# Five moves of order around the matrix products of two transformer blocks in fp32

## The diff under test

It does five things. (1) In the window attention ScalarE copies the transposed probabilities of an earlier unit (PT) ahead of the exponential of a later one, and the copies dqZ and dkT come one half later. (2) The transposes of the mixers' outputs are spread over steps -4 to 5 around the first half of w_out, in place of 0 to 5, with the banks of `mix_bank`; WT and z2 move in memory for it. (3) The last x1 block is done one half later in the first FFN body. (4) The second output matrix takes three chunks of block 0, three of block 1, and then the last chunk of each; the layer norm's sums of blocks 0 and 1 move with it, and lnG and lnB are loaded behind the first two residual blocks. (5) The last transpose of the attention's output comes one step later (85 to 86). The diff, without the allocation of `z2`, and with repeated twins of ScalarE and VectorE cut:

```diff
-    WT = at("WT", R0 + 18 * KB, [P, NH, P])
+    WT = [at("WT0", R0 + 20 * KB, [P, 4, P]), at("WT1", R0 + 14 * KB, [P, 4, P])]
...
-    OT_AT = [(61, 64), (69, 72), (77, 79), (84, 85)]
+    OT_AT = [(61, 64), (69, 72), (77, 79), (84, 86)]
...
+    MIX_TR = [-4, -2, 0, 0, 2, 3, 4, 5]
+    def mix_bank(n):
+        return (6, 6, 6, 7, 6, 7, 6, 7)[n]
...
+    OUT2 = [(0, 0), (0, 1), (0, 2), (1, 0), (1, 1), (1, 2), (0, 3), (1, 3)] + [(b, cc) for b in (2, 3) for cc in range(4)]
+    OUT2_LAST = [6, 7, 11, 15]
...
@@ gpsimd @@
-        pool.dma_start(lnG[:, :], spread(A["ln_gain_2"][0], D)).then_inc(ln_in, 16)
-        pool.dma_start(lnB[:, :], spread(A["ln_bias_2"][0], D)).then_inc(ln_in, 16)
         for b in range(FB):
+            if b == 2:
+                pool.dma_start(lnG[:, :], spread(A["ln_gain_2"][0], D)).then_inc(ln_in, 16)
+                pool.dma_start(lnB[:, :], spread(A["ln_bias_2"][0], D)).then_inc(ln_in, 16)
@@ scalar, mix_at(p) @@
+            u = p - U0 - 5
+            if 0 <= u < NU:
+                act.wait_ge(p_T, u + 1)
+                if u >= 4:
+                    act.wait_ge(nsa_pv, u // 2 - 1)
+                act.activation(PT[:, u // 2 % 2, u % 2, :], bank[6][:, 0:384], ACT.Copy).then_inc(pT_out, 1)
             u = p - U0 - 2
             if 0 <= u < NU:
                 act.wait_ge(s_max, u + 1)
...
-            u = p - U0 - 5
-            if 0 <= u < NU:
...
             for n in range(4):
-                if p == U0 + 19 + 2 * (n // 2):
+                if p == U0 + 20 + 2 * (n // 2):
                     act.wait_ge(d_T, n + 1)
...
+        def mix_hi(h):
+            for n in range(8):
+                if h == MIX_TR[n] + (2 if n < 2 else 1):
+                    tr_act(act, TB["mix"] + n, part(T2aH, MIX[n // 2][0], n % 2), (mix_bank(n),))
...
                 split_hi(act, "ffn", h // 2, h % 2, i=f)
-                if first and h == 1:
+                if first and h == 2:
                     x1_squares(FB - 1)
@@ vector @@
                 split_lo(dve, "ffn", h // 2, h % 2, i=f)
-                if first and h == 0:
+                if first and h == 1:
                     x1_block(FB - 1)
-                if first and h == 2:
+                if first and h == 3:
                     dve.wait_ge(x1_sq, FB)
...
-                if b and h == (6 if b < FB - 1 else 3):
-                    ln_block("out2", X3, xr3, xr3_in, b - 1, 4)
+            for b in range(FB - 1):
+                if p == (16, 19, 27)[b]:
+                    ln_block("out2", X3, xr3, xr3_in, b, OUT2_LAST[b])
@@ tensor @@
+        def mix_tr(h):
+            for n in range(8):
+                if h == MIX_TR[n]:
+                    if n in (1, 2):
+                        pe.wait_ge(tb_done, TB["mix"] + n)
+                    if n == 3:
+                        pe.wait_ge(d_o, 2)
+                    if n > 3:
+                        pe.wait_ge(tb_done, TB["mix"] + n - 1)
+                    pe.wait_ge(mixed_ready, n + 1)
+                    src = MIX[n // 2][1][:, n % 2, :]
+                    for a in range(4):
+                        m = pe.transpose(bank[mix_bank(n)][:, a * P:(a + 1) * P], src[:, a * P:(a + 1) * P], ident)
+                    m.then_inc(tb_full, 1)
...
-                    for n in ((0, 1), (2, 3), (4,), (5,), (6,), (7,), (), ())[h]:
...
+                    mix_tr(h)
                     if h % 2 == 0:
                         pe.wait_ge(tb_done, TB["mix"] + h + 2)
...
-        for b in range(FB):
-            for h in range(8):
-                if b == 0 and h in (0, 4, 6):
-                    pe.wait_ge(tb_done, TB["in2"] + max(h, 2) + 2)
...
+        for c, (b, cc) in enumerate(OUT2):
+            if b == FB - 1 and cc >= 2:
+                continue
+            for hf in range(2):
+                if hf == 0 and b == 0 and cc != 1:
+                    pe.wait_ge(tb_done, TB["in2"] + (4, None, 6, 8)[cc])
+                products(pe, "out2", c, hf, T2cH, T2cL, 4 * cc, BLK["out2"] + b, W, cc == 0 and hf == 0, cc == 3 and hf == 1)
+                in2_at(80 + 2 * c + hf)
```

More of the change, by code:

```diff
@@ L157, in two_blocks @@
     z1 = at("z1", PJ + 4 * KB, [P, J, W])
-    z2 = at("z2", R0 + 14 * KB, [P, J, W])
+    z2 = at("z2", R0 + 16 * KB, [P, J, W])
     cwB = at("cwB", MS + 8 * KB, [P, 3, W])
@@ L558, in _ @@
         for c in range(16):
-            load(sp, "out2", c, [(0, W, chunk(A["attn_w_out_2"][0], c % 4, c // 4 * W))])
+            b, cc = OUT2[c]
+            load(sp, "out2", c, [(0, W, chunk(A["attn_w_out_2"][0], cc, b * W))])
         with sp.Fori(0, RH // 2) as i:
@@ L758, in mix_at @@
                     act.wait_ge(w_T, n + 1)
-                    act.activation(WT[:, 4 * n:4 * n + 4, :], bank[4 + n].rearrange("p (h t) -> p h t", h=4), ACT.Copy).then_inc(wT_out, 1)
+                    act.activation(WT[n][:, :, :], bank[4 + n].rearrange("p (h t) -> p h t", h=4), ACT.Copy).then_inc(wT_out, 1)
             if p == 27:
@@ L876, in _ @@
             mix_at(p)
+            mix_hi(p - 8 * NB1)
         def x1_squares(b):
@@ L892, in _ @@
                         out1_block(NB1 - 1)
-                    if 1 <= h < 7:
-                        for n in ((0, 1), (2, 3), (4,), (5,), (6,), (7,))[h - 1]:
-                            tr_act(act, TB["mix"] + n, part(T2aH, MIX[n // 2][0], n % 2), (6, 7), n)
+                    mix_hi(h)
                     if h == 3:
@@ L1016, in _ @@
             in2_at(p)
-        for b in range(FB):
-            for h in range(8):
-                split_hi(act, "out2", 4 * b + h // 2, h % 2)
-                in2_at(80 + 8 * b + h)
+        for p in range(32):
+            split_hi(act, "out2", p // 2, p % 2)
+            in2_at(80 + p)
         def ln_rstd(L, j):
@@ L1366, in sgu_out, with mix_lo @@
                     ADD, MUL).then_inc(oc_ready, 1)
+        def mix_lo(h):
+            for n in range(8):
+                if h == MIX_TR[n] + (2 if n < 2 else 1):
+                    tr_dve(dve, TB["mix"] + n, part(T2aH, MIX[n // 2][0], n % 2), part(T2aL, MIX[n // 2][0], n % 2), (mix_bank(n),))
         for kt in range(HALF):
@@ L1386, in _ @@
                 mix_at(8 * b + h)
+                mix_lo(8 * b + h - 8 * NB1)
         def x1_block(b):
@@ L1411, in _ @@
                         mix_norm(2)
-                    if 1 <= h < 7:
-                        for n in ((0, 1), (2, 3), (4,), (5,), (6,), (7,))[h - 1]:
-                            tr_dve(dve, TB["mix"] + n, part(T2aH, MIX[n // 2][0], n % 2), part(T2aL, MIX[n // 2][0], n % 2), (6, 7), n)
+                    mix_lo(h)
                     if h == 2:
@@ L1563, in _, with ln_block @@
             in2_at(p)
-        def ln_block(ph, dst, res, res_in, b, cpb):
+        def ln_block(ph, dst, res, res_in, b, c):
             B = BLK[ph] + b
-            block_done(dve, ph, cpb * b + cpb - 1)
+            block_done(dve, ph, c)
             dve.wait_ge(res_in[b % 2], 16 * (b // 2 + 1))
@@ L1617, in ln_affine @@
             tt(d, d, Bv[:, cs_], ADD).then_inc(ready, 1)
[L1619 to L1622, removed]
-                if b and h == (6 if b < FB - 1 else 3):
-                    ln_block("out2", X3, xr3, xr3_in, b - 1, 4)
+        for p in range(32):
+            split_lo(dve, "out2", p // 2, p % 2)
+            in2_at(80 + p)
+            for b in range(FB - 1):
+                if p == (16, 19, 27)[b]:
+                    ln_block("out2", X3, xr3, xr3_in, b, OUT2_LAST[b])
         def x3_lo(n):
@@ L1817, in _ @@
                 if b and h == 3:
-                    ln_block("out3", X4, xr4, xr4_in, b - 1, 8)
+                    ln_block("out3", X4, xr4, xr4_in, b - 1, 8 * b - 1)
         ln_sum(1, 0)
@@ L2030, in mix_at @@
                 for h in range(NH):
-                    m = mm(bank[4 + h // 4][:, (h % 4) * P:(h % 4 + 1) * P], WT[:, h, :], Cv[:, :, h * HD:(h + 1) * HD], start=True, stop=True)
+                    m = mm(bank[4 + h // 4][:, (h % 4) * P:(h % 4 + 1) * P], WT[h // 4][:, h % 4, :], Cv[:, :, h * HD:(h + 1) * HD], start=True, stop=True)
                     if h % 4 == 3:
                         m.then_inc(sgu_full, 1)
+        def mix_tr(h):
+            for n in range(8):
+                if h == MIX_TR[n]:
[10 more added lines that the diff above has]
+                    m.then_inc(tb_full, 1)
         for p in range(8 * NB1):
@@ L2047, in _ @@
             mix_at(p)
+            mix_tr(p - 8 * NB1)
         def x1_tr(b):
```

## What the kernel has to compute

```python
def first_block(x, ...):
    h = rms_norm(x, norm_mix)
    a, b, c, d = split(h @ w_in)
    mixed = stack([nsa_attention(a), short_conv_mixer(b),
                   spatial_gating_mixer(c), stick_breaking_attention(d)])
    x = x + rms_norm(mixed, group_gain).reshape(B, T, 2048) @ w_out
    h = rms_norm(x, norm_ffn)
    return x + (silu(h @ w_ffn_gate) * (h @ w_ffn_up)) @ w_ffn_down   # d_ff 5632

def second_block(x, ...):
    for i in range(2):           # 0: attention_mixer, 1: retention_mixer
        y = (attention_mixer, retention_mixer)[i](x, ...)   # both end in "@ w_out"
        x = layer_norm(ALPHA * x + y, ln_gain[i], ln_bias[i])
    return x
```

## Baseline

| | before |
|---|---|
| time, median of 3 runs | 2263.67 us (2262.59 to 2264.18) |
| time of the profiled execution, and its span | 2263.47 us, 2261.7 us |
| TensorE busy | 2231.3 us (99%) |
| VectorE, ScalarE busy | 1278.3 us (57%), 1057.1 us (47%) |
| mean granted clock | 0.998 |
| moved over the span | 426.49 MB, mean 189 GB/s |

### One profiled run, no edit

The page is one execution under the profiler, slowest core; times in us unless marked ns, Lnnn a source line. Parts: engine busy times, 40 slices in busy tenths (PEclk is TensorE's granted clock), DMA queues, the critical chain, the costliest instruction groups (busy, mean ns, idle before and its releaser), DMA issues.

```text
span 2261.7 us, 27043 instructions
## 1 busy us (share of the span) xinstructions
PE 2231.3 (99%) x10472; PEld 1859.7 (82%) x10472; DVE 1278.3 (57%) x1577; ACT 1057.1 (47%) x1378; POOL 52.3 (2%) x84
## 2 busy tenths in 40 slices
PE   8999999999999999999999999999999999999998
PEld 6878888888888888888888888878888888888886
DVE  6645665544444454444455655577656565565555
ACT  5545564544444444343344556445444444454433
POOL 2000000000000000010000000000000000000000
PEclk9999999999999999999999999999999999999999
DMA  9533547655555555566565444756555545655753
GB/s 312 194 129 99 193 133 271 218 189 186 181 195 196 188 185 186 191 218 209 205 205 186 149 148 151 251 186 215 182 190 168 186 151 183 200 170 173 260 199 112
DMA packets 224900, 426.49 MB, mean 189 GB/s; under 512 B 8139, under 2 KB 43155, under 8 KB 223792
## 3 DMA queue, kind: packets, MB, share of 16 engines
q1 hardware_dynamic: 217312, 396.59, 52.5%
q0 software_dynamic: 7216, 28.41, 3.8%
q10 hardware_dynamic: 288, 0.34, 0.0%
HBM read 415.85 MB, written 8.40 MB: 188 GB/s over the span
## 4 chain that ended last, share of the span: by engine, by line
PE 97%; ACT 1%; DVE 1%; issue 0%; DMA 0%; SPq 0%; ACTq 0%
PE bank L399 29%; PE bank L401 29%; PE bank L400 29%; PE bank L432 1%; PE bank L413 1%; PE bank L415 1%; PE bank L414 1%; PE bank L2148 1%; PE bank L2130 1%; PE bank L1883 0%; ACT whi L372 0%; DVE wlo L379 0%; PE bank L2252 0%; PE bank L2254 0%; PE bank L2253 0%; PE bank L2137 0%
## 5 line engine op out<-in xcount | busy, mean ns | idle before, releaser
L379 DVE TENSOR_TENSOR wlo<-raw,whi 128x1024 fp32r<-128x1024 f32 x752 | 906.1, 1218 | 764.2 <-ACT whi L372 760.7
L372 ACT ACTIVATE whi<-raw 128x1024 fp32r<-128x1024 f32 x752 | 781.6, 1055 | 653.9 <-PE bank L401 645.5
L399 PE MATMUL bank<-whi,T1H 128*128 128x512 f32 (+1 forms) x2112 | 831.7, 394 | 11.9 <-DVE wlo L379 11.9
L401 PE MATMUL bank<-whi,T1L 128*128 128x512 f32 (+1 forms) x2112 | 821.1, 389 | 0.0
L400 PE MATMUL bank<-wlo,T1H 128*128 128x512 f32 (+1 forms) x2112 | 820.6, 389 | 0.0
L399 PEld LDWEIGHTS bank<-whi,T1H 128*128 128x128 f32 x2112 | 397.7, 188 | 92.2 <-issue 8.9
L401 PEld LDWEIGHTS bank<-whi,T1L 128*128 128x128 f32 x2112 | 397.3, 188 | 82.8
L400 PEld LDWEIGHTS bank<-wlo,T1H 128*128 128x128 f32 x2112 | 397.7, 188 | 78.8
L399 PE MATMUL bank<-whi,T2bH 128*128 128x512 f32 x352 | 137.3, 390 | 0.0
L401 PE MATMUL bank<-whi,T2bL 128*128 128x512 f32 x352 | 137.0, 389 | 0.0
L400 PE MATMUL bank<-wlo,T2bH 128*128 128x512 f32 x352 | 136.9, 389 | 0.0
(11 more groups left out here) (397 smaller groups left out, 1679.5 us busy)
## 6 DMA issues: line engine op xcount, KB each, us to landing
raw<-in_ret_w_in SPq DMA_DIRECT2D x64, 1024.0 KB, 5.1
raw<-in_w_ffn_gate SPq DMA_DIRECT2D x44, 1024.0 KB, 5.2
raw<-in_w_ffn_up SPq DMA_DIRECT2D x44, 1024.0 KB, 5.1
raw<-in_w_ffn_down SPq DMA_DIRECT2D x44, 1024.0 KB, 5.1
raw<-in_attn_w_in SPq DMA_DIRECT2D x40, 1024.0 KB, 5.1
raw<-in_w_in SPq DMA_DIRECT2D x39, 1024.0 KB, 5.0
raw<-in_ret_w_in SPq DMA_DIRECT2D x64, 512.0 KB, 4.5
raw<-in_ret_w_out SPq DMA_DIRECT2D x32, 1024.0 KB, 5.0
```

Source lines behind the costliest of these rows:

```text
L372: eng.activation(hi_[:, s, :, :n], raw[:, c % RAWS, HALF * hf:HALF * (hf + 1), :n], ACT.Copy).then_inc(hi_ready, 1)
L379: eng.tensor_tensor(lo[:, s, :, :n], raw[:, c % RAWS, HALF * hf:HALF * (hf + 1), :n], hi_[:, s, :, :n].bitcast(F32), ALU.subtract).then_in ...
L399: eng.matmul(o, TH[:, kt, xs], hi_[:, s, t, :n], start=first and t == 0, stop=False)
L401: m = eng.matmul(o, TL[:, kt, xs], hi_[:, s, t, :n], start=False, stop=last and t == HALF - 1)
```

## A guess before measuring

The prediction took TensorE to bound the kernel: stalls of 3.39 + 1.93 + 1.76 + 1.06 + 1.41 = 9.55 us, less some 0.5, left 9 us, so 2263.67 - 9.0 = 2254.7 us, between 2252.5 and 2258.0.

## Timing with the edit

About level: a run takes 0.47% less time than it did.

The kernel after takes 2252.51 us (median of 5 runs, 2252.08 to 2253.43), the kernel before 2262.93 us on the same chip (5 runs, 2262.59 to 2264.18): 10.42 us less, a ratio of 0.9953 with a 95% interval of 0.9938 to 0.9968. The forecast gain was 9.0 us, to 2254.7 us; the time lies at the very foot of the stated range (2252.5 to 2258.0).

What follows compares the result with a forecast made beforehand.

Steps and rivals of the forecast that it cites:

- TensorE is the bound, and only its stalls at the touched places can be won: Whole kernel: TensorE busy all 981 us from 424 to 1405 us; moving work gains only its standing time at touched places.
- Every stall goes: Five touched places: TensorE's losses of 3.39, 1.93, 1.76, 1.06 and 1.41 us were all counted as gained.
- the 2.44 alone: Window attention: four dqZ copies (2.44 us) ahead of a whi split cost TensorE, with the dkT copies, 1.93 us.
- The untouched waits stay: Opening and middle norm: the opening 8.9 us and the 1.4 us wait for T1L remain.
- 0.5 us off for short new waits: Scattered transposes: some 0.5 us taken off the gain for short waits and switches they bring, leaving 9 us.
- The sum of 9.55 us: Window attention 3.39 and 1.93, start of w_out 1.76, last x1 block 1.06, second output matrix 1.41 us.
- The time itself, 2254.67 us: Whole kernel: 2263.67 us before less 9.0 us, given as 2254.7 us.
- The strongest way to the other side: TensorE waits for tb_done at early transposes and for the second output matrix's first residual block; some 6 us each, 2267 us.

## Looking back

### Why the prediction was right in kind and short in size

The main cause of the outcome: TensorE bounds the kernel (its matmuls are busy for 99% of the span), and the five moves took away five separate groups of stalls of it, worth 3.47, 2.57, 1.51, 1.35 and 1.67 us by the starts of its matmuls, 10.57 us in all, against 10.42 us by the medians (2262.93 to 2252.51). Each move made alone on the kernel before shifted its stretch by nearly the same amount: 3.43, 2.58, 1.49, 1.38 and 1.67 us, 10.55 in sum. By the medians the five alone gave 3.60, 2.58, 1.21, 1.15 and 2.02 us, 10.56 in sum. By their 95% intervals only the first of these five medians is clear of no change, and they differ from the shifts by up to 0.35 us; that the sums agree so well is in part luck. The sizes rest on the starts, read from one execution of each kernel. The change without its two largest moves was 4.59 us faster than the kernel before.

Point by point, what the prediction said:

- TensorE is the bound, and only its stalls at the touched places can be won: right. Between the five stretches TensorE's starts keep their distances within 0.04 us.
- Every stall goes: right, with one small part given back. The wait for PT goes because its copy now lies inside ScalarE's wait for the next maximum. The copies dqZ and dkT, and the last x1 block, had to wait for TensorE and stood ahead of a split that was ready; now that split comes first, and the waiting work starts no later (with the copies alone moved, ScalarE's wait ahead of dqZ fell from 4.77 to 1.68 us). The stall came of both, this wait and the 2.44 us that the four dqZ copies take; the prediction named the 2.44 alone. The transposes of group A have time to reach T2aL, and three chunks of block 1 cover the last T2cL (whether its transpose needed to come a step later wasn't tried).
- The untouched waits stay (8.9 us at the start, 1.4 for T1L): right.
- 0.5 us off for short new waits: about right as a term. The wait for the normed Cu grew from 0.2 to 0.5 us, and the window at w_out keeps 0.46 us idle. With the spread transposes alone it grew by the same amount, so it belongs to that move. There TensorE ends the products ahead of it 1.78 us sooner than before (334.22 for 336.00 us), but VectorE begins the norm only 1.59 us sooner (333.80 for 335.39).
- The sum of 9.55 us, each of its five terms read as window length less TensorE's busy time: this is the step that failed. The terms stand for the right stalls, but each is too small, since a stall costs more than its idle time. The same places, net of the 0.46 us left, lost 9.09 us of idle time and gave 10.57 us.
- The time itself, 2254.67 us, was 2.16 us too high. Of that 1.42 us is the gain (9.0 forecast, 10.42 measured); the other 0.74 us is no part of the mechanism: the kernel before had a median of 2263.67 us over three runs, and of 2262.93 over five.

| place | idle time that went | shift of TensorE's starts |
|---|---|---|
| PT behind the exponential | 3.39 | 3.47 |
| dqZ and dkT ahead of splits, two stalls | 1.93 | 2.57 |
| first block of w_out | 1.76 - 0.46 = 1.30 | 1.51 |
| last x1 block | 1.06 | 1.35 |
| last transpose at the second output matrix | 1.41 | 1.67 |

The missing part is 0.2 to 0.3 us for each stall at four of the five places. A product is shown as 0.39 us long and yet the next starts 0.227 us after it, so at the stall of the last x1 block, which is a single one, 0.16 us is hidden under the bar of the last matmul; and the second start behind it is 0.11 us late, with 0.05 to 0.07 on the next ones. The busy time of TensorE itself tells the same: it fell by 1.9 us with not one matmul fewer. At PT the extra is small (0.08 us): behind its waits the kernel before came from the transposes of PB to the next product in 0.27 to 0.28 us, where the kernel after takes 0.44 to 0.48 us in those steps and 0.25 us later on. It waits for a split there, though the profile lists no wait: VectorE's split ends at 151.17 us and the product starts at 151.22. At a unit ahead of its first wait the kernel before takes 0.48 us too. So the two first waits for PT had hidden some 0.2 us each that TensorE now spends on the split.

The Trainium skill, "Perfetto Trace Analysis", section "Identifying the Most-Contended Engine", says that the matmul busy share is not a good measure of how close TensorE is to its limit, because matmuls are pipelined, and points to the share of the peak rate reached and to the busy time of the weight loads. This trace agrees as to the matmuls: their busy time fell by 1.9 us with the same matmuls, while that of the weight loads stayed nearly the same (1859.7 and 1860.6 us), so span less weight loads fell by 11.9 us, nearer to the span's 11.0 than the 9.1 of the matmul rows, and on its far side. Starts are closer than either: 10.57 us at the five places, and 0.35 us ahead of the first of them.

The strongest way to the other side, that TensorE would wait for the early transposes or for the residual blocks of the second output matrix, did not come: no such wait stands in the profile after.

### What to carry to other kernels

Where one engine is nearly full, price a stall by the distance between the starts around it, less the usual distance, and follow the starts until they are regular again; idle time between bars understates it when instructions overlap, here by 0.2 to 0.3 us for each stall of 0.25 to 1.7 us at four of the five places. An engine that alternates between feeding the bottleneck and helping something else should do its ready work ahead of work that waits: here a copy that was ready went ahead of an exponential that waited, and splits that were ready ahead of copies and a block that waited. Such gains add up when the stalls are apart: by the starts, each is the same alone and together within 0.1 us.

### What the runs showed of the hardware beside that

TensorE's clock drops once near the start, in the kernel before and in the one after. The kernel before:

```profile
121.07 3.64 PE L1986 MATMUL bank<-small,qZ 128*128 128x15 f32 x32
...
125.68 0.63 PE L400 MATMUL bank<-wlo,T1H 128*128 128x512 f32 x1
126.11 0.63 PE L401 MATMUL bank<-whi,T1L 128*128 128x512 f32 x1
```

The window view of the same kernel gives the clock (the third number from the end):

```profile
124.00:125.00 1.00, 1.00 (x9) 0.95 (x9) 0.25 (x2) 0.00 (x0) 0.00 (x0) 1.00 0.00 0
125.00:126.00 1.00, 1.00 (x5) 0.79 (x4) 0.93 (x6) 0.00 (x0) 0.00 (x0) 0.73 0.00 0
126.00:127.00 1.00, 1.00 (x4) 0.71 (x4) 0.55 (x2) 0.38 (x2) 0.00 (x0) 0.50 0.00 0
```

The granted clock is 0.50, its lower level of 1.2 GHz, and products start every 0.43 us instead of 0.23; eight of them cost some 1.6 us. It had been full (1.00) until then, and what TensorE did just before were 32 matmuls of only 15 columns, during which the profile calls it busy without a break. These alone don't bring the drop: with dqZ and dkT alone, and with the second output matrix alone, the same 32 matmuls start at 121.75 and 121.97 us, and the products behind them go on every 0.23 us. With dqZ and dkT alone the drop came elsewhere, some 1.3 us behind the end of the 2.56 us wait for PT:

```profile
152.89 0.52 PE L1869 MATMUL bank<-cst,PB 128*128 128x128 f32 x3 [2.56 <-ACT PT L814]
...
154.55 0.63 PE L401 MATMUL bank<-whi,T1L 128*128 128x512 f32 x1
154.97 0.63 PE L399 MATMUL bank<-whi,T1H 128*128 128x512 f32 x1
```

The two later waits for PT did not occur there; most likely the slower products gave ScalarE the time, which no run shows by itself. In the profiled execution of the second output matrix alone no stretch from 100 to 170 us shows it. The Trainium skill, "TensorE: Matmul & The Clock Gate", Part 1, describes two clock levels and an activity monitor that chooses between them by how busy TensorE has been; the two levels are those seen here. Why the drop comes in one place or the other wasn't tried. It does not explain the result, since the kernels before and after both have it near 125 us, but it is one of the things that move single executions: in the two that lack the drop near 125 us, the transposes that stand at 134.47 us in the kernel before came 0.93 and 0.71 us earlier (1.6 us less the 0.68 and 0.90 by which the 32 matmuls came later). That is why the moves of some 1.4 us were read from the starts between two such places.
